# Streamed weights laid out by the host as whole 1 MB blocks, 8 KB to a partition

**Trace summary.** The page is one execution under the profiler, slowest core; times in us unless marked ns, Lnnn a source line. Parts: engine busy times, 40 slices in busy tenths (PEclk is TensorE's granted clock), DMA queues, the critical chain, the costliest instruction groups (busy, mean ns, idle before and its releaser), DMA issues.

```text
span 1597.5 us, 21130 instructions
## 1 busy us (share of the span) xinstructions
PE 1525.7 (96%) x8063; PEld 1315.0 (82%) x8063; DVE 1200.1 (75%) x1198; ACT 930.0 (58%) x769; POOL 60.7 (4%) x81
## 2 busy tenths in 40 slices
PE   4998999989899889999999999999999999999997
PEld 3977999989898577888888888887888888887886
DVE  3783444434568379898888899888989989888885
ACT  3423433334452256777767777776777776776773
POOL 3112000000011100000000000000000000000000
PEclk8999999999999989999999999999999999999999
DMA  9516445534432439999979999997999998998990
GB/s 287 157 32 194 158 158 167 173 136 158 158 87 62 158 107 356 371 363 384 371 285 341 376 368 374 368 356 288 361 375 369 371 371 291 378 369 311 371 355 30
DMA packets 207919, 429.29 MB, mean 269 GB/s; under 512 B 9168, under 2 KB 58256, under 8 KB 207824
## 3 DMA queue, kind: packets, MB, share of 16 engines
q1 hardware_dynamic: 202912, 424.67, 75.0%
q0 software_dynamic: 1984, 2.10, 0.8%
q10 hardware_dynamic: 2928, 1.18, 0.4%
HBM read 425.55 MB, written 2.37 MB: 268 GB/s over the span
## 4 chain that ended last, share of the span: by engine, by line
issue 66%; PE 26%; DVE 5%; DMA 1%; POOL 1%; ACT 1%; SPq 0%; ACTq 0%; POOLq 0%; DVEq 0%
PE bank L499 23%; DVE work L1266 2%; DMA ring<-in_w_in 1%; PE bank L590 1%; PE bank L466 1%; POOL rstd_tok L1591 1%; DVE r L1119 1%; PE bank L485 1%; PE bank L476 1%; DVE w_lo L1092 0%; DVE r L1164 0%; DVE work L1172 0%; ACT w_hi L898 0%; ACT h L950 0%; DVE work L1231 0%
## 5 line engine op out<-in xcount | busy, mean ns | idle before, releaser
L1525 DVE TENSOR_TENSOR w_lo<-ring,w_hi 128x2048 fp32r<-128x2048 f32 x320 | 731.0, 2289 | 96.5 <-ACT w_hi L1032 95.7
L1032 ACT ACTIVATE w_hi<-ring 128x2048 fp32r<-128x2048 f32 x320 | 613.4, 1919 | 180.8 <-PE bank L740 180.8
L740 PE MATMUL bank<-w_hi,x_hi 128*128 128x512 f32 x896 | 355.3, 397 | 5.8 <-issue 4.1
L740 PE MATMUL bank<-w_hi,x_lo 128*128 128x512 f32 x896 | 349.5, 390 | 0.0
L740 PE MATMUL bank<-w_lo,x_hi 128*128 128x512 f32 x896 | 348.7, 389 | 0.0
L499 PE MATMUL bank<-x_hi,w_hi 128*128 128x288 f32 x704 | 212.1, 301 | 10.7 <-DVE x_lo L1098 10.7
L499 PE MATMUL bank<-x_lo,w_hi 128*128 128x288 f32 x704 | 209.8, 298 | 0.0
L499 PE MATMUL bank<-x_hi,w_lo 128*128 128x288 f32 x704 | 209.0, 297 | 0.0
L740 PEld LDWEIGHTS bank<-w_hi,x_hi 128*128 128x128 f32 x896 | 168.2, 188 | 42.3 <-DVE w_lo L1525 4.8
L740 PEld LDWEIGHTS bank<-w_hi,x_lo 128*128 128x128 f32 x896 | 168.1, 188 | 36.0
L740 PEld LDWEIGHTS bank<-w_lo,x_hi 128*128 128x128 f32 x896 | 168.4, 188 | 33.0
(11 more groups left out here) (216 smaller groups left out, 1807.4 us busy)
## 6 DMA issues: line engine op xcount, KB each, us to landing
ring<-in_w_e_gate SPq DMA_DIRECT2D x112, 1024.0 KB, 7.2
ring<-in_w_e_up SPq DMA_DIRECT2D x112, 1024.0 KB, 7.4
ring<-in_w_e_down SPq DMA_DIRECT2D x112, 1024.0 KB, 6.9
ring<-in_w_in SPq DMA_DIRECT2D x16, 1024.0 KB, 9.1
ring<-in_w_ff_gate SPq DMA_DIRECT2D x14, 1024.0 KB, 5.1
ring<-in_w_ff_up SPq DMA_DIRECT2D x14, 1024.0 KB, 5.1
ring<-in_w_ff_down SPq DMA_DIRECT2D x14, 1024.0 KB, 4.9
ring<-in_w_out SPq DMA_DIRECT2D x8, 1024.0 KB, 7.6
```

Of the source, the lines that this page charges most:

```text
L740: ins = mm(out, x, w[slot][:, columns], start=(first and n == 0), stop=(last and n == 2), skip_group_check=True)
L1032: A(w_hi[(CUT0 + p) % SPLIT][:, :], ring[(START + p) % SLOTS][:, :], ACT.Copy).then_inc(hi_done, 1)
L1525: V.tensor_tensor(w_lo[(CUT0 + p) % SPLIT][:, :], ring[(START + p) % SLOTS][:, :], w_hi[(CUT0 + p) % SPLIT][:, :].bitcast(F32), ALU.subtra ...
```

**Starting point.**

| what | value |
|---|---|
| time, median of 3 runs | 1600.26 us (1600.11 to 1600.94) |
| the profiled execution: its own time, its span | 1599.27 us, 1597.5 us |
| busy: TensorE, VectorE, ScalarE | 1525.7 us (96%), 1200.1 us (75%), 930.0 us (58%) |
| DMA packets, bytes | 207,919, 429.29 MB, mean 269 GB/s |
| packets under 2 KB, under 8 KB | 58,256, 207,824 |
| stretch 200 to 350 us (dense gate and up): TensorE busy, DMA share, rate | 145.15 us, 0.48, 157 GB/s |
| stretch 620 to 1000 us (experts): TensorE busy, DMA share, rate | 377.54 us, 0.98, 360 GB/s |
| stretch 1000 to 1200 us (experts): TensorE busy, DMA share, rate | 197.77 us, 0.96, 350 GB/s |
| granted TensorE clock, mean of the run | 0.981 |

**Task.**

```python
for i in range(2):
    z = h @ p['w_in'][i]                          # 1024 -> 2048
    ...                                           # four mixers: conv, gMLP, gated conv, pooling
    mix = concatenate([y_a, y_b, y_c, y_d], axis=-1) @ p['w_out'][i]
    h = layer_norm(ALPHA * h + mix, ...)
    if i % 2 == 0:
        f = (silu(flat @ w_gate) * (flat @ w_up)) @ w_down     # 1024 -> 3584 -> 1024
    else:
        f = moe_swiglu(flat, w_router, w_e_gate, w_e_up, w_e_down)  # top 2 of 8, each 1024 -> 3584 -> 1024
    h = layer_norm(ALPHA * h + f, ...)
```

**Change tried.** The host stores every streamed weight as a row of blocks of 128 x 2048 float32, in the order in which a chunk stands in its ring slot. Each load then reads one contiguous megabyte and writes 8 KB to each partition; the order of the loads, their sizes, their waits and all arithmetic on the chip stay as they were.

```diff
-                stream.append((in_chunk(t_in["w_in"][layer], c), z_ready, 16 * layer + FPC * (j + 1)))
+                stream.append((t_in["w_in"][layer, 0, c], z_ready, 16 * layer + FPC * (j + 1)))
...
-                slot = down_of(c) if src.shape[2] == D_MODEL else slot_of(c)
-                sp.dma_start(slot, src).then_inc(ring_in[c % SLOTS], 16)
+                sp.dma_start(ring[c % SLOTS][:, :], src).then_inc(ring_in[c % SLOTS], 16)
...
                     if kind == "down":
-                        rows = GC // 2
-                        at = g * GC + half * rows
-                        src = w[bass.ds(expert, 1), at:at + rows, :]
-                        slot = down_of(c)
+                        src = w[bass.ds(expert, 1), 2 * g + half, 0]
                     else:
-                        rows = D_MODEL // 2
-                        src = w[bass.ds(expert, 1), half * rows:(half + 1) * rows, g * GC:(g + 1) * GC]
-                        slot = ring[c % SLOTS][:, :].rearrange("p (k n) -> p k n", n=GC)
-                    src = src.rearrange("e (k p) n -> p (e k) n", p=P)
-                    sp.dma_start(slot, src).then_inc(ring_in[c % SLOTS], 16)
+                        src = w[bass.ds(expert, 1), half, g]
+                    sp.dma_start(ring[c % SLOTS][:, :], src.rearrange("e p n -> p (e n)")).then_inc(ring_in[c % SLOTS], 16)
...
+def blocks(w, rows, cols):
+
+    lead, (r, c) = w.shape[:-2], w.shape[-2:]
+    n = len(lead)
+    w = w.reshape(*lead, r // rows, rows // P, P, c // cols, cols)
+    w = w.transpose(*range(n), n, n + 3, n + 2, n + 1, n + 4)
+    return w.reshape(*lead, r // rows, c // cols, P, CH)
...
+    for name in ("w_in", "w_ff_gate", "w_ff_up"):
+        arrays[name] = blocks(x[name], D_MODEL, FPC * P)
+    for name in ("w_e_gate", "w_e_up"):
+        arrays[name] = blocks(x[name], D_MODEL // 2, GC)
+    for name in ("w_out", "w_ff_down", "w_e_down"):
+        arrays[name] = blocks(x[name], FPC * P, D_MODEL)
```

More of the change, by code:

```diff
@@ L314, in sample_cols @@
             return v[:, SEQ:TOKENS].rearrange("p (s l) -> p s l", s=DEC_BATCH)
[L317 to L321, removed]
         Y_ORDER = [6, 7, 4, 5, 2, 3, 0, 1]
@@ L333, in build @@
                 done = (w_out_done, 3 * layer + j + 1) if j < 3 else (proj_ready, KB * (proj_uses + 1))
-                stream.append((down_rows(t_in["w_out"][layer], c), *done))
+                stream.append((t_in["w_out"][layer, c, 0], *done))
             proj_uses += 1
@@ L337, in build @@
                 for g in range(GROUPS):
-                    stream.append((in_chunk(t_in["w_ff_gate"][0], g), gate_ready, FPC * (g + 1)))
-                    stream.append((in_chunk(t_in["w_ff_up"][0], g), up_ready, FPC * (g + 1)))
+                    stream.append((t_in["w_ff_gate"][0, 0, g], gate_ready, FPC * (g + 1)))
+                    stream.append((t_in["w_ff_up"][0, 0, g], up_ready, FPC * (g + 1)))
                 for g in range(GROUPS):
                     done = (down_chunk, FPC * (g + 1)) if g < GROUPS - 1 else (proj_ready, 8 * proj_uses + 8)
-                    stream.append((down_rows(t_in["w_ff_down"][0], g), *done))
+                    stream.append((t_in["w_ff_down"][0, g, 0], *done))
                 proj_uses += 1
@@ L369, in item_arrived @@
             eng.wait_ge(ring_in[c % SLOTS], i * (16 * CPI // SLOTS) + 16 * (c // SLOTS + 1))
[L371 to L375, removed]
         def before_split(p):
@@ L1711 @@
     arrays["bs_t"] = bias.repeat(MB * P // HEADS, axis=1)
-    for name in ("w_in", "w_out", "w_pool", "w_router", "w_ff_gate", "w_ff_up", "w_ff_down", "w_e_gate", "w_e_up", "w_e_down"):
+    for name in ("w_pool", "w_router"):
         arrays[name] = x[name]
+    for name in ("w_in", "w_ff_gate", "w_ff_up"):
[4 more added lines that the diff above has]
+        arrays[name] = blocks(x[name], FPC * P, D_MODEL)
     nc = _bacc.Bacc("TRN2", target_bir_lowering=False, num_devices=1)
```

**Effect.** The edit hardly moved the run time (-0.16%).

| | before | after |
|---|---|---|
| median of 21 runs | 1600.22 us (1598.77 to 1604.97) | 1597.89 us (1596.40 to 1602.88) |
| ratio, 95% interval | | 0.9984 (0.9978 to 0.9990) |
| the profiled execution, its span | 1599.27 us, 1597.5 us | 1602.88 us, 1601.1 us |
| DMA packets | 207,919 | 65,327 |

By the ratio the change takes 0.16% off, about 2.6 us (1.6 to 3.5).

A forecast was written before the change was run, and what follows sets the result against it. TensorE was taken to bound the expert stage, with the DMA engines following demand. Expert and dense stages gave 0 us, the start at most 1.1: 1600.26 - 1.1 = about 1599.2; predicted 1599.0 us, between 1595 and 1603.

The forecast's parts named there:

- the expert stage would give nothing: Expert stage, 555 to 1588 us: TensorE works almost without a gap, so earlier landings only lengthen SyncE's wait; 0 us.
- the dense stage would give nothing: Dense stage: the DMA engines are only about 48% busy there, so the change gives 0 us.
- the second chunk at the start lies on the path: Kernel start: this load holds ScalarE's second cut 1.56 us, to 24.40; the LayerNorm that releases TensorE stands behind.
- a gain of at most 26.34 - 25.23 = 1.1 us: Kernel start: VectorE's second subtraction, begun at 26.34, would start at 25.23 with the chunk in time; at most 1.1 us.
- so nothing more comes of it: Kernel start: the first cut follows the squares, so the start gains nothing beyond the 1.1 us.
- The way to a slower time: Expert item boundaries: instruction reads wait some 2 us more behind longer packets; about 1604 us; slower by over 0.2%: 0.16.
- within 0.2%: Whole kernel: time within 0.2% of before, chance 0.60; faster by over 0.2% had 0.24, slower 0.16.

**Why the time fell by 0.16%, and where the prediction missed.**

The main cause: at the start of the kernel the second 1 MB weight chunk lands at about 22 us or sooner instead of 24.4, and VectorE's work on it stands, in program order, ahead of the LayerNorm step that releases TensorE. That release came at 27.93 to 29.49 us in the four profiles whose first chunks travel in packets of 8 KB (two of the changed kernel, one with the first layer's eight chunks alone changed, one with all but the expert chunks), and at 30.13 to 30.35 us in the three with packets of 1 KB and the other loads unmoved: 1.75 us apart on average. At 45 us, behind the first matmuls of the input projection, the same two sets stand 2.1 us apart on average. Changing the first eight chunks alone gave a ratio of 0.9989 (0.9981 to 0.9998), or 1.8 us; changing the 336 expert chunks alone gave 0.9996 (0.9987 to 1.0005). The chunk is sooner because its queue shares the DMA engines with small parameter loads: from 12 to 20 us it moved 1.09 MB in packets of 1 KB and 1.93 MB in packets of 8 KB, against about as many packets of the other hardware queue each time. With the first eight chunks laid out as blocks but still read in packets of 1 KB, the time was 1.0003 of before; with the old layout and those parameter loads issued later, it was 0.9970.

Point by point. The changed kernel was profiled twice, in an execution of 1602.88 us and in one of 1596.62 us.

- That the expert stage would give nothing, since TensorE sets its pace and SyncE waits for ring slots, held between the boundaries of its items, where the matmuls of the second profile keep step with before to within 0.1 us. SyncE's wait only grew, from 151.0 to 159.5 and 154.8 us in 200. At the boundaries it is not settled. TensorE stands idle at two of them for no reason that the profile shows: 1.63 to 2.64 us in the three profiles with expert chunks as blocks, under 2 us in four of six cases, and 2.00 us or more in all nine such cases of the other profiles. The expert chunks alone gave no measurable difference, but up to 2.1 us would fit the interval.
- That the dense stage would give nothing was right within the measurement: all chunks but the experts' gave 0.9989, the same as the first layer's alone.
- That the second chunk at the start lies on the path was right. The size of its gain was not: with that chunk in time, VectorE's second subtraction was to start at 25.23 us, when the first ends, "a gain of at most 26.34 - 25.23 = 1.1 us". TensorE's release moved by 0.74 us in the first profile, and by 2.30 us in the second (30.23 to 27.93). The step that failed is the one under this bound: that ScalarE's copy (the cut) of the first chunk would stay at 20.92 us because it follows the squares of the LayerNorm, "so nothing more comes of it". That 20.92 belonged to one execution. In the profile before, the LayerNorm sums, the squares:

```profile
9.50 6.76 PE L466 MATMUL bank<-h,ones_model 128*128 128x288 f32 x16 [9.50 <-DMA h<-in_x_t]
18.13 2.78 ACT L870 ACTIVATE ybuf<-h 128x288 f32<-128x288 f32 x8
```

  and in the second profile after, with the first cut behind them:

```profile
9.46 5.83 PE L447 MATMUL bank<-h,ones_model 128*128 128x288 f32 x16 [9.46 <-DMA h<-in_x_t]
17.15 2.77 ACT L851 ACTIVATE ybuf<-h 128x288 f32<-128x288 f32 x8
19.83 1.89 ACT L879 ACTIVATE w_hi<-ring 128x2048 fp32r<-128x2048 f32 x1
```

  TensorE began these sums at 1.2 GHz, with passes 0.48 us apart, and rose to 2.4 GHz while at them, with passes 0.24 us apart: after eleven of the sixteen passes, at 14.9 us, in the profile before; at 12.9 us in the second profile after, and at 15.7 us in the first. An early rise made no odds with packets of 1 KB beside the small loads, because both chunks came late: with the expert chunks alone changed, the squares were done 0.6 us sooner than before, but the first cut waited 0.80 us for its own chunk, until 21.06 us, and the release still came at 30.35 us. With packets of 8 KB no cut waited over 0.20 us, and an early clock paid in full. The measured 2.6 us (1.6 to 3.5) lies above the bound of 1.1.
- In the first profile after, even the 0.74 us was given back at once. Below, for the kernel before and for that profile, are the stretches at the first matmuls of the input projection (busy us and count of TensorE first; granted clock third from the end), before:

```profile
35.00:38.50 3.50, 2.93 (x12) 2.96 (x13) 2.31 (x7) 3.50 (x9) 0.00 (x0) 0.50 1.10 348
38.80:45.00 6.20, 6.20 (x48) 6.20 (x48) 3.12 (x3) 3.79 (x5) 0.00 (x0) 1.00 0.58 165
```

  and after:

```profile
35.00:38.50 3.50, 3.50 (x15) 3.50 (x16) 1.92 (x6) 3.50 (x9) 0.06 (x1) 0.50 0.70 245
38.80:45.00 6.20, 6.20 (x46) 6.20 (x46) 3.18 (x3) 3.01 (x2) 4.76 (x4) 0.94 0.18 42
```

  TensorE started sooner but stayed at 1.2 GHz longer (0.94 instead of 1.00 in the second stretch), and the lead fell from 0.75 to 0.03 us. In the second profile after, only 0.17 of 2.3 us was lost there. The first pair of profiles alone would have said that the start gives nothing.
- The way to a slower time, instruction reads held up by long packets at the boundaries of the expert stage's items, didn't show: the two idle spells there came to 4.1 us before, to 4.6 and 3.3 us in the two profiles after, and to 3.9 us with the expert chunks alone changed.
- The forecast of 1599.0 us stands 1.1 us above the measured 1597.89, within its range of 1595 to 1603, and "within 0.2%" held, though nearer to that edge than the sum had it. It is the width of the range that held, not the sum: its only gain, 1.1 us, is less than half of the measured one.

Open: the full change gave 0.9984 and 0.9980 in two comparisons, its first eight chunks 0.9989; the intervals overlap, and no run settles whether the remaining 1 us or so is real. The shorter idle spells at the item boundaries are one place where it could lie; that the layout shortens them is not shown.

**What to carry to other kernels.**

When a load lies on the path at the start of a kernel, ask what else shares the DMA engines just then: lengthening its packets helps against small loads of other queues, and issuing those small loads later helped more here (4.9 us against 2.6, though part of it came from the tokens, whose load it brought in 3 us sooner). Where loads only refill a ring that the compute engines empty, better packets lengthened the loader's wait, and any gain beside that was too small to tell here. A floor read from one execution ("the cut can't start before 20.92") holds for that execution alone: look for what a late event was hiding.

**What the runs showed of the hardware.**

From 25 to 34 us SyncE's queue was alone on the DMA engines before, and nearly alone after. The whole-block chunks moved faster than the strided ones. Before (the window's mean):

```profile
DMA packets 3108, 3.13 MB, mean 348 GB/s; under 512 B 48, under 2 KB 3108, under 8 KB 3108
```

After:

```profile
DMA packets 935, 3.68 MB, mean 409 GB/s; under 512 B 311, under 2 KB 515, under 8 KB 515
```

That is 348 GB/s with packets of 1 KB and 409 GB/s with packets of 8 KB, the latter with 0.24 MB of ScalarE's small loads between them; SyncE's queue by itself moved 3.13 and 3.44 MB. The first layer's chunks laid out as blocks but read in packets of 1 KB moved 349 GB/s, so it is the packets' length that counts here too. The Trainium skill, page "DMA: Bandwidth & Descriptors", section "Specifications", gives about 358 GB/s for a core, a memory stack's 716 GB/s divided by its two cores. The one core at work here moved 409, so that share didn't hold it back.

The small loads pay for it: the router's weights, which ScalarE's queue issues last, took 33.7 us from issue to landing after and 19.4 us before. GpSimd waited for them after (total us, times, longest us), and not before:

```profile
POOL ws_t L1598 <- DMA w_router<-in_w_router: 9.0, 1, 9.0
```

It then waited again for the first mixer until 51.19 us, as before (51.21 us), so this cost nothing that the profile shows.

Executions of one program differ by single clock steps of TensorE. In one profile of the changed kernel it fell to 1.2 GHz at two item boundaries, behind idle spells of 1.93 and 2.64 us, at some 1.6 us a time; in the other it kept 2.4 GHz at both, behind spells of 1.63 and 1.64 us. The length of the spell alone doesn't decide: with the expert chunks alone changed TensorE fell after 1.81 us, in the kernel before it kept its clock after 2.07 us, and with the first layer's blocks in packets of 1 KB after 2.77 us.
